# Gate spreading on one core: fp16 operands interleaved by two tokens, VectorE instructions of 2048 elements

## The chip, the cores and the metric

The kernel runs on one core of one Trainium2 chip. The metric is device microseconds from launch to end. Times of this kernel differ from run to run by some tens of microseconds in about 3,800, so each time is a median of runs, and a profiled execution is named as such.

## The reference

The model is two blocks one after the other on 512 tokens of width 1024. The first has a recurrent and convolutional mixer and then a feed-forward part with retrieved experts; the second is a two-layer network of feed-forward parts, an mLSTM mixer and an attention mixer. The change touches only the retrieval of the experts:

```python
def retrieve(xt):
    q = einsum("td,de->te", xt, w_q).reshape(PEER_BLOCK, PEER_HEADS, 2, PEER_HALF)
    s = einsum("thpc,hpkc->thpk", q, sub_keys)
    s1, i1 = top_k(s[:, :, 0], 16)
    s2, i2 = top_k(s[:, :, 1], 16)
    cand_s = (s1[..., :, None] + s2[..., None, :]).reshape(..., 256)
    cand_i = (i1[..., :, None] * 128 + i2[..., None, :]).reshape(..., 256)
    top_s, pos = top_k(cand_s, 16)
    idx = take_along_axis(cand_i, pos, axis=-1)
    gate = softmax(top_s, axis=-1)
    u, v = expert_u[idx], expert_v[idx]
    act = gelu(einsum("thkd,td->thk", u, xt))
    return einsum("thk,thkd->td", gate * act, v)
```

Each token picks 8 x 16 = 128 of 16,384 experts, and an expert's number is a pair of keys, each below 128.

## The kernel before

The first 128 tokens fetch the rows of their own experts. The other 384 tokens (DENSE) are computed against all experts, with a gate that is zero where a token did not pick an expert. For that the gates of a token, 128 numbers with two key indices each, have to be spread into a 128 x 128 matrix. This is done by matmul: with the picks on the partitions, the stationary operand has, for each key of the second index, a one where the pick has that key (`hot2`), and the moving operand the same for the first index (`hot1`) times the gate (`rows1`). The gate is split into two fp16 parts (GATE_PARTS = 2), scaled up by 2^15, whose products add up in one PSUM bank. So each token takes two fp16 matmuls of 128 x 128 by 128 columns, line 1395.

The stage is `spread_gates`. It runs 24 weight panels (SPREAD_PANELS) in turns of four (SLOTS); a panel here is a slot. In a slot TensorE first makes the panel's products for the 384 tokens in `part_products`: eight chunks, each with high and low inputs against the panel's high part (lines 292 and 293), and then eight against its low part (line 299), 24 load and matmul pairs of 384 columns. Then it spreads 16 tokens in four batches of four: 32 pairs. Before the first and the third batch it waits for `rows_ready`, before each batch for its PSUM bank (`evac`).

VectorE makes the operands for eight tokens at a time into one of two half buffers (h = 0, 1): two comparisons of the key indices with all keys (lines 1356 and 1358), a semaphore (`hot_ready`), and two multiplications by the parts of the gate (line 1362). Each is 128 x 1024 fp16. It waits for `done`, the batches that used the half buffer before. In memory the tokens are interleaved by four: element (key a, token t) of a block lies at 4 a + t, so that a VectorE operand is four tokens in a row, repeated for each key, and a matmul operand of one token is read with a step of four elements, 8 bytes.

ScalarE rounds the next panel to its high part (lines 250 and 252), applies the activation to the panel's product (line 1094), and copies each spread bank out (line 1425). GpSimd subtracts the high part from the panel to get the low part, two halves a panel (line 278). The SP queue loads panels into a ring of four, stores the activations, and stores the spread gates once in four slots. Behind the 24 slots stand four panels without spreading, and then the stage that reads the stored gates.

Of the kernel before, what the change touches and what calls it, by code (L numbers as in the profile page):

```python
# [21 lines left out]
FP = mybir.dt.float32  # L22
FR = mybir.dt.float32r
HF = mybir.dt.float16
U32 = mybir.dt.uint32
ALU = mybir.AluOpType
ACT = mybir.ActivationFunctionType
AX = mybir.AxisListType.X

P = 128  # L30
T = 512
# [10 lines left out]
HEADS, KEYS, TOPK = 8, 128, 16  # L42
# [28 lines left out]
SLOTS = 4  # L71
PANEL = DC * P
PARTS = 2
HALF = PANEL // 2
# [144 lines left out]
def low_count(p):  # L219
    return p + 1 + SLOTS  # L220
# [50 lines left out]
            split_low_panel(m, pool, i * body + (first + k), s, width)  # L271


def split_low_panel(m, pool, p, s, width=PANEL):

    for ready, done, at in ((m.half_high, m.half_low, slice(0, HALF)), (m.high, m.low, slice(HALF, width))):
        pool.wait_ge(ready, p + 1)
        m.nc.gpsimd.tensor_tensor(m.w_lo[:, s % PARTS, at], m.ring[:, s, at], m.w_hi[:, s % PARTS, at].bitcast(FP),  # L278
                                  ALU.subtract).then_inc(done, 1)


def part_products(m, pe, at, out, s, chunks, hi, lo, first, last, ready=None):
# [22 lines left out]
def n_hi(m, tokens=slice(0, T)):  # L305
    return lambda c: m.n_hi[:, c, tokens]
# [760 lines left out]
GATHERED = 128  # L1067
DENSE = T - GATHERED
# [10 lines left out]
GATE_PARTS = 2  # L1079
GATE_UP = 2.0 ** 15  # L1080
# [190 lines left out]
def spread_gates(m, io, found, picked):  # L1271
# [3 lines left out]
    nc = m.nc  # L1275
# [3 lines left out]
    TURNS = U // SLOTS  # L1279
    assert AFTER_PANELS == SLOTS  # L1280
    BATCH = 4
    BATCHES = 4
    PAIR = 2
    assert U * BATCH * BATCHES == DENSE and SPREAD_T == SLOTS * BATCH * BATCHES
    activated = m.sem("parked_activated")
    stored = [m.sem(f"parked_stored{s}") for s in range(SLOTS)]
    rows_ready = m.sem("spread_rows_ready")
    done = m.sem("spread_products")
# [6 lines left out]
    hot_ready = m.sem("spread_hot_ready")  # L1295
    count = m.const[:, COUNT:COUNT + P]
    G = io["gates"].rearrange("g p t n -> p g t n")
    with ExitStack() as ctx:
# [3 lines left out]
        total = space.take(TT, HEADS)  # L1302
        number = space.take(KEYS)

        keys16 = m.tensor("spread_keys", BATCH, P, dt=HF, ctx=ctx)
        index16 = m.tensor("spread_indices", 2, DENSE, dt=HF, ctx=ctx)
        gate16 = m.tensor("spread_gate_parts", GATE_PARTS, DENSE, dt=HF, ctx=ctx)
        hot2 = m.tensor("spread_hot2", 2, PAIR * BATCH * P, dt=HF, ctx=ctx)
        hot1 = m.tensor("spread_hot1", 2, PAIR * BATCH * P, dt=HF, ctx=ctx)
        rows1 = m.tensor("spread_rows1", 2, GATE_PARTS, PAIR * BATCH * P, dt=HF, ctx=ctx)  # L1310
        keys_by_token = keys16.rearrange("p t a -> p (t a)").rearrange("p (a t) -> p a t", t=BATCH)
        every_key = keys_by_token.unsqueeze(1).to_broadcast([P, PAIR, KEYS, BATCH])

        def by_block(flat):
            return flat.rearrange("p (b a t) -> p b a t", b=PAIR, t=BATCH)

        def tokens(row, at):
            return row[:, bass.ds(at, PAIR * BATCH)].rearrange("p (b t) -> p b t", b=PAIR).unsqueeze(2)\
                .to_broadcast([P, PAIR, KEYS, BATCH])
        with nc.Block() as block:  # L1320
            @block.vector
            def _(dve):
                dve.wait_ge(expd, 1)
                e = found[:, :, 2 * P:3 * P].rearrange("p t (h k) -> p t h k", h=HEADS)
                m.vector_order.step(dve, nc.vector.tensor_reduce(total, e, AX, ALU.add))
                m.vector_order.step(dve, nc.vector.reciprocal(total, total))
                nc.vector.tensor_tensor(e, e, total.unsqueeze(3).to_broadcast([P, TT, HEADS, TOPK]), ALU.mult)\
                  .then_inc(gated, 1)
                m.vector_order.step(dve, nc.vector.tensor_copy(
                    keys_by_token, count.unsqueeze(2).to_broadcast([P, KEYS, BATCH])))  # L1330
                own = found[0:GATHERED, 0, :]
                m.vector_order.step(dve, nc.vector.scalar_tensor_tensor(
                    out=number[0:GATHERED, :], in0=own[:, 0:P], scalar=float(KEYS), in1=own[:, P:2 * P],
                    op0=ALU.mult, op1=ALU.add))
                dve.wait_ge(gated, 1)
                for k in range(COPIES):
                    place, slots = slice(k * GATHERED, (k + 1) * GATHERED), slice(k * PICKS, (k + 1) * PICKS)
                    nc.vector.tensor_copy(picked.expert[place, :], number[0:GATHERED, slots])
                    m.vector_order.step(dve, nc.vector.tensor_copy(
                        picked.gate[place, :], own[:, 2 * P + k * PICKS:2 * P + (k + 1) * PICKS]))  # L1340
                dve.sem_inc(done, 2 * PAIR)
                dve.wait_ge(turned, 1)
                value = m.bank[6][:, GATHERED:T]
                m.vector_order.step(dve, nc.vector.tensor_scalar(gate16[:, 0, :], value, GATE_UP, None, ALU.mult))
                m.vector_order.step(dve, nc.vector.scalar_tensor_tensor(
                    out=gate16[:, 1, :], in0=value, scalar=GATE_UP, in1=gate16[:, 0, :], op0=ALU.mult, op1=ALU.subtract))
                dve.sem_inc(gt_ready, 1)
                dve.wait_ge(gt_ready, 2)
                for s in range(SLOTS):
                    dve.wait_ge(stored[s], 16 + 16 * U0 // SLOTS)  # L1350
                with dve.Fori(0, DENSE // BATCH // PAIR // 2) as i:
                    for h in range(2):
                        t0 = i * (2 * PAIR * BATCH) + h * PAIR * BATCH

                        dve.wait_ge(done, i * (2 * PAIR) + (h + 1) * PAIR)
                        nc.vector.tensor_tensor(by_block(hot2[:, h, :]), tokens(index16[:, 1, :], t0), every_key,
                                                ALU.is_equal)
                        nc.vector.tensor_tensor(by_block(hot1[:, h, :]), tokens(index16[:, 0, :], t0), every_key,
                                                ALU.is_equal).then_inc(hot_ready, 1)
                        dve.wait_ge(hot_ready, i * 2 + h + 1)  # L1360
                        for k in range(GATE_PARTS):
                            ins = nc.vector.tensor_tensor(by_block(rows1[:, h, k, :]), by_block(hot1[:, h, :]),
                                                          tokens(gate16[:, k, :], t0), ALU.mult)
                        ins.then_inc(rows_ready, 1)

            @block.gpsimd
            def _(pool):
                for h in range(2):
                    pool.sem_inc(gate_stored[h], 16)
                split_low(m, pool, U + AFTER_PANELS)  # L1370

            @block.tensor
            def _(pe):
# [8 lines left out]
                with pe.Fori(0, U // SLOTS) as i:  # L1382
                    for s in range(SLOTS):
                        pe.wait_ge(m.bank_free[s], i + (fill0 + 1))
                        part_products(m, pe, i * SLOTS + low_count(first + s), m.bank[s][:, 0:DENSE], s, DC, n_hi(m, DENSE_TOKENS), n_lo(m, DENSE_TOKENS),
                                      True, True).then_inc(m.used, 1)
                        for b in range(BATCHES):
                            k = s * BATCHES + b
                            h, place = b // PAIR, b % PAIR
                            if place == 0:  # L1390
                                pe.wait_ge(rows_ready, i * (SLOTS * BATCHES // PAIR) + k // PAIR + 1)
                            pe.wait_ge(evac, i * (SLOTS * BATCHES) + k + 1)
                            for u in range(BATCH):
                                for j in range(GATE_PARTS):
                                    ins = nc.tensor.matmul(m.bank[4 + b][:, u * P:(u + 1) * P],
                                                           by_block(hot2[:, h, :])[:, place, :, u],
                                                           by_block(rows1[:, h, j, :])[:, place, :, u],
                                                           start=(u == 0 and j == 0),
                                                           stop=(u == BATCH - 1 and j == GATE_PARTS - 1),
                                                           skip_group_check=True)  # L1400
                            ins.then_inc(done, 1)
# [6 lines left out]
            def _(act):  # L1408
# [1 line left out]
                nc.scalar.activation(e, e, ACT.Exp).then_inc(expd, 1)  # L1410
                act.wait_ge(turned, 1)
                for w in range(2):
                    ins = nc.scalar.activation(index16[:, w, :], m.bank[4 + w][:, GATHERED:T], ACT.Copy)
                ins.then_inc(gt_ready, 1)

                def turn(i, r):
# [2038 lines left out]
```

## Time and profile before

| what | value |
|---|---|
| median of 3 runs | 3786.23 us |
| the runs | 3774.37 to 3798.65 us |
| the profiled execution | 3782.49 us |
| its span, first to last instruction | 3780.7 us |
| mean granted TensorE clock | 0.97 of 2.4 GHz |
| TensorE, VectorE, ScalarE, GpSimd busy | 95%, 57%, 40%, 51% of the span |

The span lies inside the time of its execution; the rest is what stands around the instructions. A busy share is an average over all stages; the rows below are taken from the stage of the change, and a few from elsewhere where the same kind of instruction stands in another form.

### The profile page before, as it was taken

The numbers are of one execution on the slowest core, as the hardware profiler recorded it, in microseconds if no ns is written. First come the engines' busy times: TensorE is split into PE (matmuls) and PEld (weight loads), VectorE is DVE, ScalarE is ACT, GpSimd is POOL, SyncE is SP. The second block draws the span as 40 slices with busy tenths as digits, with TensorE's granted clock in tenths as the row PEclk, the third lists the DMA queues.
The fourth block names the chain that finished last, engine by engine and source line by source line (L and its number), as shares of the span: only waits on it lengthen the run. The fifth ranks groups of instructions, "written<-read, shape, count | busy, mean of one in ns | idle before, by whom it ended". The sixth has DMA issues, their size and how long they took to land. (4 is left out here: it accounts for less than half of the span.)

```text
span 3780.7 us, 50559 instructions
## 1 busy us (share of the span) xinstructions
PE 3597.0 (95%) x17260; PEld 3066.2 (81%) x17260; DVE 2138.2 (57%) x3425; ACT 1499.7 (40%) x2624; POOL 1916.7 (51%) x1466
## 2 busy tenths in 40 slices
PE   7988999899999989999999998999999999899999
PEld 5746899898999989998887765788778887567887
DVE  4875599885799977665333536433343332554330
ACT  2342455674333324354332444443234432444432
POOL 0453477345777867755544432454445544024454
PEclk9999999999999999999999998999999999799999
DMA  4202345466999979942233211223222233012233
GB/s 181 73 17 84 102 163 169 157 222 247 376 385 381 402 295 341 345 173 96 95 94 104 84 56 39 92 97 94 89 86 98 94 94 128 12 37 92 97 93 93
DMA packets 170409, 565.13 MB, mean 149 GB/s; under 512 B 15122, under 2 KB 55186, under 8 KB 152757
## 3 DMA queue, kind: packets, MB, share of 16 engines
q1 hardware_dynamic: 151860, 429.52, 33.8%
q0 software_dynamic: 18432, 134.23, 8.9%
q8 instruction: 54, 0.88, 0.1%
q14 instruction: 63, 0.51, 0.0%
HBM read 516.23 MB, written 47.45 MB: 149 GB/s over the span
## 5 line engine op out<-in xcount | busy, mean ns | idle before, releaser
L278 POOL TENSOR_TENSOR weight_low<-weight_ring,weight_high 128x512 fp32r<-128x512 f32 x1264 | 1726.0, 1387 | 1720.9 <-ACT weight_high L250 1396.5
L292 PE MATMUL banks<-normed_high,weight_high 128*128 128x512 f32 (+1 forms) x2528 | 952.9, 377 | 29.2 <-DVE normed_low L882 8.6
L293 PE MATMUL banks<-normed_low,weight_high 128*128 128x512 f32 (+1 forms) x2528 | 942.0, 373 | 0.0
L250 ACT ACTIVATE weight_high<-weight_ring 128x512 fp32r<-128x512 f32 x632 | 398.6, 631 | 1308.7 <-PE banks L299 1252.2
L299 PE MATMUL banks<-normed_high,weight_low 128*128 128x512 f32 (+1 forms) x2528 | 573.7, 368 | 5.6 <-POOL weight_low L278 5.3
L292 PEld LDWEIGHTS banks<-normed_high,weight_high 128*128 128x128 f32 x2528 | 485.4, 192 | 99.6 <-issue 26.0
L293 PEld LDWEIGHTS banks<-normed_low,weight_high 128*128 128x128 f32 x2528 | 485.1, 192 | 62.0 <-issue 2.6
L299 PEld LDWEIGHTS banks<-normed_high,weight_low 128*128 128x128 f32 x2528 | 462.9, 188 | 67.8 <-POOL weight_low L278 8.8
L252 ACT ACTIVATE weight_high<-weight_ring 128x512 fp32r<-128x512 f32 (+1 forms) x632 | 389.6, 617 | 90.2 <-PE banks L299 79.8
L2051 DVE TENSOR_TENSOR square<-square,banks 128x512 f32<-128x512 f32 x88 | 60.4, 687 | 410.0 <-PE banks L299 408.4
L292 PE MATMUL banks<-parked_high,weight_high 128*128 128x384 f32 x768 | 260.3, 339 | 20.1 <-DVE parked_low L1593 13.7
L293 PE MATMUL banks<-parked_low,weight_high 128*128 128x384 f32 x768 | 259.0, 337 | 0.0
L2073 DVE SCALAR_TENSOR_TENSOR residual<-banks,residual 128x512 f32<-128x512 f32 x32 | 22.1, 691 | 362.9 <-PE banks L299 362.9
L292 PE MATMUL banks<-hidden_high,weight_high 128*128 128x512 f32 x576 | 224.1, 389 | 0.0
L293 PE MATMUL banks<-hidden_low,weight_high 128*128 128x512 f32 x576 | 224.1, 389 | 0.0
L1535 DVE SCALAR_TENSOR_TENSOR picked_rows<-picked_rows,banks 128x1024 f32<-128x1024 f32 x128 | 155.6, 1216 | 58.5 <-DMA picked_rows<-in_expert_rows,picked_experts 58.4
L292 PE MATMUL banks<-middle_high,weight_high 128*128 128x512 f32 x448 | 179.6, 401 | 0.0
L293 PE MATMUL banks<-middle_low,weight_high 128*128 128x512 f32 x448 | 176.3, 394 | 0.0
L1541 DVE SCALAR_TENSOR_TENSOR banks<-picked_rows,picked_weight,banks 128x1024 f32<-128x1024 f32 x128 | 164.1, 1282 | 1.5 <-ACT picked_weight L1553 1.5
L292 PEld LDWEIGHTS banks<-parked_high,weight_high 128*128 128x128 f32 x768 | 146.3, 190 | 22.7 <-DVE parked_low L1593 14.7
L1524 POOL DMA_INDIRECT picked_rows<-in_expert_rows,picked_experts x128 | 132.7, 1036 | 45.3 <-DVE banks L1541 28.5
L299 PE MATMUL banks<-parked_high,weight_low 128*128 128x384 f32 x768 | 152.2, 340 | 0.0
(373 smaller groups left out, 5624.2 us busy)
## 6 DMA issues: line engine op xcount, KB each, us to landing
weight_ring<-in_experts SPq DMA_DIRECT2D x256, 512.0 KB, 6.8
weight_ring<-in_ffn_gate SPq DMA_DIRECT2D x88, 512.0 KB, 3.7
weight_ring<-in_ffn_up SPq DMA_DIRECT2D x88, 512.0 KB, 3.7
weight_ring<-in_ffn_down SPq DMA_DIRECT2D x64, 512.0 KB, 3.5
expert_gates<-spread_space SPq DMA_DIRECT2D x6, 4096.0 KB, 13.2
parked_space<-expert_gates SPq DMA_DIRECT2D x24, 768.0 KB, 10.0
parked_space<-parked_activations SPq DMA_DIRECT2D x20, 768.0 KB, 12.4
weight_ring<-in_a_w_in SPq DMA_DIRECT2D x28, 512.0 KB, 3.7
```

Of the source, the lines that this page charges most:

```text
L250: m.nc.scalar.activation(m.w_hi[:, s % PARTS, 0:HALF], m.ring[:, s, 0:HALF], ACT.Copy).then_inc(m.half_high, 1)
L252: m.nc.scalar.activation(m.w_hi[:, s % PARTS, HALF:width], m.ring[:, s, HALF:width], ACT.Copy).then_inc(m.high, 1)
L278: m.nc.gpsimd.tensor_tensor(m.w_lo[:, s % PARTS, at], m.ring[:, s, at], m.w_hi[:, s % PARTS, at].bitcast(FP), ALU.subtract).then_inc(done, 1)
L292: m.nc.tensor.matmul(out, w_hi, hi(c), start=(first and c == 0), stop=False)
L293: m.nc.tensor.matmul(out, w_hi, lo(c), start=False, stop=False)
L299: ins = m.nc.tensor.matmul(out, w_lo, hi(c), start=False, stop=(last and c == chunks - 1))
L1524: m.nc.gpsimd.indirect_dma_start(picked.rows[:, k % ROWS, :], None, io["expert_rows"], bass.IndirectOffsetOnAxis(ap=picked.expert[:, k:k + ...
L1535: m.nc.vector.scalar_tensor_tensor(out=halves[:, 0], in0=halves[:, 0], scalar=1.0, in1=picked.token, op0=ALU.mult, op1=ALU.mult, accum_out ...
L1541: m.nc.vector.scalar_tensor_tensor(out=picked.total, in0=halves[:, 1], scalar=picked.weight[:, k:k + 1], in1=picked.total, op0=ALU.mult, o ...
L2051: nc.vector.tensor_tensor(tile, tile, m.bank[2 * v + 1][:, :], ALU.mult).then_inc(product.sem, 1)
L2073: ins = nc.vector.scalar_tensor_tensor(out=x, in0=m.bank[c % 4][:, :], scalar=0.5, in1=x, op0=ALU.mult, op1=ALU.add)
```

## The change

Tokens are interleaved by two in place of four (RUN = 2): element (key a, token t) of a run lies at 2 a + t, and a run is 256 elements. The second and the first comparison of a run lie behind each other in one buffer (`hots`), as do the index rows in `index16` and the gate parts in `gate16`, in runs of two. One comparison and one multiplication of 2048 elements then serve a half buffer. The matmuls read one token with a step of two elements, 4 bytes. VectorE's loop has 6 turns of 8 half buffers in place of 24 turns of 2. The helper for the low part is split in two functions; GpSimd issues the same instructions.

```diff
+def split_low_half(m, eng, ops, p, s, half, width=PANEL):
+
+    ready, done, at = ((m.half_high, m.half_low, slice(0, HALF)), (m.high, m.low, slice(HALF, width)))[half]
+    eng.wait_ge(ready, p + 1)
+    ops.tensor_tensor(m.w_lo[:, s % PARTS, at], m.ring[:, s, at], m.w_hi[:, s % PARTS, at].bitcast(FP),
+                      ALU.subtract).then_inc(done, 1)
 def split_low_panel(m, pool, p, s, width=PANEL):
-    for ready, done, at in ((m.half_high, m.half_low, slice(0, HALF)), (m.high, m.low, slice(HALF, width))):
-        pool.wait_ge(ready, p + 1)
-        m.nc.gpsimd.tensor_tensor(m.w_lo[:, s % PARTS, at], m.ring[:, s, at], m.w_hi[:, s % PARTS, at].bitcast(FP),
-                                  ALU.subtract).then_inc(done, 1)
+    for half in range(2):
+        split_low_half(m, pool, m.nc.gpsimd, p, s, half, width)
...
+    RUN = 2
+    RUNS = PAIR * BATCH // RUN
...
-        hot2 = m.tensor("spread_hot2", 2, PAIR * BATCH * P, dt=HF, ctx=ctx)
-        hot1 = m.tensor("spread_hot1", 2, PAIR * BATCH * P, dt=HF, ctx=ctx)
-        rows1 = m.tensor("spread_rows1", 2, GATE_PARTS, PAIR * BATCH * P, dt=HF, ctx=ctx)
...
+        hots = m.tensor("spread_hot", 2, RUNS, 2, KEYS * RUN, dt=HF, ctx=ctx)
+        rows1 = m.tensor("spread_rows1", 2, RUNS, GATE_PARTS, KEYS * RUN, dt=HF, ctx=ctx)
+        keys_by_token = keys16.rearrange("p (a t) -> p a t", t=RUN)
+        every_key = keys_by_token.unsqueeze(1).to_broadcast([P, 2 * RUNS, KEYS, RUN])
...
+        def tokens(flat, at):
+            return flat[:, bass.ds(at * 2, 2 * PAIR * BATCH)].rearrange("p (b t) -> p b t", t=RUN).unsqueeze(2)\
+                .to_broadcast([P, 2 * RUNS, KEYS, RUN])
...
-                with dve.Fori(0, DENSE // BATCH // PAIR // 2) as i:
-                    for h in range(2):
-                        t0 = i * (2 * PAIR * BATCH) + h * PAIR * BATCH
-                        dve.wait_ge(done, i * (2 * PAIR) + (h + 1) * PAIR)
-                        nc.vector.tensor_tensor(by_block(hot2[:, h, :]), tokens(index16[:, 1, :], t0), every_key,
-                                                ALU.is_equal)
-                        nc.vector.tensor_tensor(by_block(hot1[:, h, :]), tokens(index16[:, 0, :], t0), every_key,
-                                                ALU.is_equal).then_inc(hot_ready, 1)
-                        dve.wait_ge(hot_ready, i * 2 + h + 1)
-                        for k in range(GATE_PARTS):
-                            ins = nc.vector.tensor_tensor(by_block(rows1[:, h, k, :]), by_block(hot1[:, h, :]),
-                                                          tokens(gate16[:, k, :], t0), ALU.mult)
-                        ins.then_inc(rows_ready, 1)
+                def batch(i, s, h):
+                    pair = s * 2 + h
+                    t0 = i * (SLOTS * 2 * PAIR * BATCH) + pair * PAIR * BATCH
+                    dve.wait_ge(done, i * (SLOTS * 2 * PAIR) + (pair + 1) * PAIR)
+                    spread = hots[:, h].rearrange("p b w n -> p (b w) n").rearrange("p c (a t) -> p c a t", t=RUN)
+                    nc.vector.tensor_tensor(spread, tokens(index16, t0), every_key, ALU.is_equal).then_inc(hot_ready, 1)
+                    dve.wait_ge(hot_ready, i * (2 * SLOTS) + pair + 1)
+                    flat = rows1[:, h].rearrange("p b k n -> p (b k) n").rearrange("p c (a t) -> p c a t", t=RUN)
+                    firsts = hots[:, h, :, 1, :].unsqueeze(2).to_broadcast([P, RUNS, GATE_PARTS, KEYS * RUN])
+                    nc.vector.tensor_tensor(flat, firsts, tokens(gate16, t0), ALU.mult).then_inc(rows_ready, 1)
...
                             for u in range(BATCH):
+                                run = (place * BATCH + u) // RUN
                                 for j in range(GATE_PARTS):
                                     ins = nc.tensor.matmul(m.bank[4 + b][:, u * P:(u + 1) * P],
-                                                           by_block(hot2[:, h, :])[:, place, :, u],
-                                                           by_block(rows1[:, h, j, :])[:, place, :, u],
+                                                           by_key(hots[:, h, run, 0, :])[:, :, u % RUN],
+                                                           by_key(rows1[:, h, run, j, :])[:, :, u % RUN],
```

## Rows read from the trace of the kernel before

**Rows 1.** The page, part 1: busy time, share of the span and instructions of each engine.

```profile
PE 3597.0 (95%) x17260; PEld 3066.2 (81%) x17260; DVE 2138.2 (57%) x3425; ACT 1499.7 (40%) x2624; POOL 1916.7 (51%) x1466
```

**Rows 2.** Busy us by stretch: length, PE, PEld, DVE, ACT, POOL, PEclk, DMA share, GB/s.

```profile
683.00:870.00 187.00, 187.00 (x1321) 182.05 (x1320) 155.89 (x185) 134.19 (x171) 75.76 (x46) 1.00 0.58 202
...
424.40:438.80 14.40, 14.29 (x129) 14.32 (x129) 10.65 (x16) 12.22 (x23) 0.00 (x0) 1.00 0.01 1
```

**Rows 3.** Groups of instructions by shape, 683 to 870 us: busy us, mean ns, idle before.

```profile
L1362 DVE TENSOR_TENSOR spread_rows<-spread_hot,spread_gate_parts 128x1024 f16<-128x1024 f16 x93 | 99.1, 1105 | 5.7
...
L1395 PE MATMUL banks<-spread_rows,spread_hot 128*128 128x128 f16 x766 | 94.7, 297 | 0.0
...
L1395 PEld LDWEIGHTS banks<-spread_rows,spread_hot 128*128 128x128 f16 x764 | 86.4, 117 | 4.9 <-issue 3.6
...
L1356 DVE TENSOR_TENSOR spread_hot<-spread_indices,spread_keys 128x1024 f16<-128x1024 f16 x46 | 31.6, 688 | 22.8 <-PE banks L1395 22.8
```

**Rows 4.** Instructions in order of time, TensorE: start us, us, engine, line, operands.

```profile
690.55 3.94 PE L1395 MATMUL banks<-spread_rows,spread_hot 128*128 128x128 f16 x32
...
697.12 1.55 PE L299 MATMUL banks<-normed_high,weight_low 128*128 128x384 f32 x8
...
698.51 3.66 PEld L1395 LDWEIGHTS banks<-spread_rows,spread_hot 128*128 128x128 f16 x32 [0.16 <-issue]
...
698.51 3.95 PE L1395 MATMUL banks<-spread_rows,spread_hot 128*128 128x128 f16 x32
...
702.17 0.21 PEld L292 LDWEIGHTS banks<-normed_high,weight_high 128*128 128x128 f32 x1
```

**Rows 5.** Waits, 683 to 870 us: us in total, times, longest.

```profile
DVE spread_hot L1356 <- PE banks L1395: 22.8, 23, 2.6
```

**Rows 6.** Instructions in order of time, VectorE, one slot.

```profile
700.75 0.69 DVE L1356 TENSOR_TENSOR spread_hot<-spread_indices,spread_keys 128x1024 f16<-128x1024 f16 x1 [0.67 <-PE banks L1395]
...
701.35 0.69 DVE L1358 TENSOR_TENSOR spread_hot<-spread_indices,spread_keys 128x1024 f16<-128x1024 f16 x1
...
702.16 1.29 DVE L1362 TENSOR_TENSOR spread_rows<-spread_hot,spread_gate_parts 128x1024 f16<-128x1024 f16 x2
...
703.37 0.68 DVE L1356 TENSOR_TENSOR spread_hot<-spread_indices,spread_keys 128x1024 f16<-128x1024 f16 x1
...
704.78 3.27 DVE L1362 TENSOR_TENSOR spread_rows<-spread_hot,spread_gate_parts 128x1024 f16<-128x1024 f16 x2
...
708.72 0.69 DVE L1356 TENSOR_TENSOR spread_hot<-spread_indices,spread_keys 128x1024 f16<-128x1024 f16 x1 [0.67 <-PE banks L1395]
```

**Rows 7.** Instructions in order of time, GpSimd, before the slots and inside one.

```profile
667.62 2.49 POOL L278 TENSOR_TENSOR weight_low<-weight_ring,weight_high 128x512 fp32r<-128x512 f32 x2 [7.62 <-POOLq L1137]
...
696.15 3.37 POOL L278 TENSOR_TENSOR weight_low<-weight_ring,weight_high 128x512 fp32r<-128x512 f32 x2 [3.77 <-ACT weight_high L250]
```

**Rows 8.** Groups of instructions by shape, whole span, VectorE.

```profile
L1232 DVE TENSOR_TENSOR route_space<-route_space 128x2048 f32<-128x2048 f32 x4 | 9.1, 2275 | 0.0
...
L1327 DVE TENSOR_TENSOR found_experts<-found_experts,spread_space 128x512 f32<-128x512 f32 x1 | 0.7, 692 | 0.0
...
L1344 DVE TENSOR_SCALAR spread_gate_parts<-banks 128x384 f16<-128x384 f32 x1 | 0.6, 558 | 1.9 <-PE banks L1378 1.9
```

**Rows 9.** Instructions in order of time, TensorE's weight loads, score products.

```profile
424.48 14.37 PEld L1167 LDWEIGHTS banks<-route_space 128*128 128x128 f32 x128 [1.43 <-issue]
...
438.77 0.19 PEld L292 LDWEIGHTS banks<-normed_high,weight_high 128*128 128x128 f32 x1
```

**Rows 10.** The chain that ended last, in order of time: two neighbouring weight panels.

```profile
3422.13 1.81 PE banks L299 x8
...
3427.57 1.81 PE banks L299 x8
```

**Rows 11.** Groups of instructions by shape, 424 to 440 us.

```profile
L1167 PEld LDWEIGHTS banks<-route_space 128*128 128x128 f32 x128 | 14.4, 192 | 1.4 <-issue 1.4
```

More of the change, by code:

```diff
@@ L1303, in spread_gates, with of_kind, by_key @@
         number = space.take(KEYS)
-        keys16 = m.tensor("spread_keys", BATCH, P, dt=HF, ctx=ctx)
-        index16 = m.tensor("spread_indices", 2, DENSE, dt=HF, ctx=ctx)
-        gate16 = m.tensor("spread_gate_parts", GATE_PARTS, DENSE, dt=HF, ctx=ctx)
-        hot2 = m.tensor("spread_hot2", 2, PAIR * BATCH * P, dt=HF, ctx=ctx)
-        hot1 = m.tensor("spread_hot1", 2, PAIR * BATCH * P, dt=HF, ctx=ctx)
-        rows1 = m.tensor("spread_rows1", 2, GATE_PARTS, PAIR * BATCH * P, dt=HF, ctx=ctx)
[L1311 to L1319, printed above, removed]
+        keys16 = m.tensor("spread_keys", RUN * P, dt=HF, ctx=ctx)
+        index16 = m.tensor("spread_indices", 2 * DENSE, dt=HF, ctx=ctx)
+        gate16 = m.tensor("spread_gate_parts", GATE_PARTS * DENSE, dt=HF, ctx=ctx)
+        hots = m.tensor("spread_hot", 2, RUNS, 2, KEYS * RUN, dt=HF, ctx=ctx)
+        rows1 = m.tensor("spread_rows1", 2, RUNS, GATE_PARTS, KEYS * RUN, dt=HF, ctx=ctx)
+        keys_by_token = keys16.rearrange("p (a t) -> p a t", t=RUN)
+        every_key = keys_by_token.unsqueeze(1).to_broadcast([P, 2 * RUNS, KEYS, RUN])
+        def of_kind(flat, w):
+            return flat.rearrange("p (n w t) -> p n w t", w=2, t=RUN)[:, :, w, :]
+        def by_key(flat):
+            return flat.rearrange("p (a t) -> p a t", t=RUN)
+        def tokens(flat, at):
+            return flat[:, bass.ds(at * 2, 2 * PAIR * BATCH)].rearrange("p (b t) -> p b t", t=RUN).unsqueeze(2)\
+                .to_broadcast([P, 2 * RUNS, KEYS, RUN])
         with nc.Block() as block:
@@ L1329, in _ @@
                 m.vector_order.step(dve, nc.vector.tensor_copy(
-                    keys_by_token, count.unsqueeze(2).to_broadcast([P, KEYS, BATCH])))
+                    keys_by_token, count.unsqueeze(2).to_broadcast([P, KEYS, RUN])))
                 own = found[0:GATHERED, 0, :]
@@ L1342, in _ @@
                 dve.wait_ge(turned, 1)
-                value = m.bank[6][:, GATHERED:T]
-                m.vector_order.step(dve, nc.vector.tensor_scalar(gate16[:, 0, :], value, GATE_UP, None, ALU.mult))
+                value = m.bank[6][:, GATHERED:T].rearrange("p (n t) -> p n t", t=RUN)
+                gate_high, gate_low = of_kind(gate16, 0), of_kind(gate16, 1)
+                m.vector_order.step(dve, nc.vector.tensor_scalar(gate_high, value, GATE_UP, None, ALU.mult))
                 m.vector_order.step(dve, nc.vector.scalar_tensor_tensor(
-                    out=gate16[:, 1, :], in0=value, scalar=GATE_UP, in1=gate16[:, 0, :], op0=ALU.mult, op1=ALU.subtract))
+                    out=gate_low, in0=value, scalar=GATE_UP, in1=gate_high, op0=ALU.mult, op1=ALU.subtract))
                 dve.sem_inc(gt_ready, 1)
@@ L1350, in _ @@
                     dve.wait_ge(stored[s], 16 + 16 * U0 // SLOTS)
-                with dve.Fori(0, DENSE // BATCH // PAIR // 2) as i:
-                    for h in range(2):
-                        t0 = i * (2 * PAIR * BATCH) + h * PAIR * BATCH
-                        dve.wait_ge(done, i * (2 * PAIR) + (h + 1) * PAIR)
-                        nc.vector.tensor_tensor(by_block(hot2[:, h, :]), tokens(index16[:, 1, :], t0), every_key,
-                                                ALU.is_equal)
-                        nc.vector.tensor_tensor(by_block(hot1[:, h, :]), tokens(index16[:, 0, :], t0), every_key,
-                                                ALU.is_equal).then_inc(hot_ready, 1)
-                        dve.wait_ge(hot_ready, i * 2 + h + 1)
-                        for k in range(GATE_PARTS):
-                            ins = nc.vector.tensor_tensor(by_block(rows1[:, h, k, :]), by_block(hot1[:, h, :]),
-                                                          tokens(gate16[:, k, :], t0), ALU.mult)
-                        ins.then_inc(rows_ready, 1)
+                def batch(i, s, h):
[8 more added lines that the diff above has]
+                    nc.vector.tensor_tensor(flat, firsts, tokens(gate16, t0), ALU.mult).then_inc(rows_ready, 1)
+                with dve.Fori(0, TURNS) as i:
+                    for s in range(SLOTS):
+                        for h in range(2):
+                            batch(i, s, h)
             @block.gpsimd
@@ L1412, in _ @@
                 for w in range(2):
-                    ins = nc.scalar.activation(index16[:, w, :], m.bank[4 + w][:, GATHERED:T], ACT.Copy)
+                    ins = nc.scalar.activation(of_kind(index16, 1 - w),
+                                               m.bank[4 + w][:, GATHERED:T].rearrange("p (n t) -> p n t", t=RUN), ACT.Copy)
                 ins.then_inc(gt_ready, 1)
```

## Prediction

> **What bounds the kernel now.** The page comes first: TensorE is busy for 95% of the span, VectorE for 57% [rows 1]. These are averages over many stages, so I then ask for the one stage that the change touches, from the first spread products at 683 us to the last at 870 us. In that window TensorE is busy for 187.00 of 187.00 us at the full granted clock, VectorE for 156 us, ScalarE for 134 us and GpSimd for 76 us [rows 2]. The groups of that window say what TensorE does there: the 768 fp16 matmuls of line 1395 (766 in the window), each with its own load of weights, beside the ordinary panel products [rows 3]. TensorE in order of time gives the period: the 32 fp16 pairs of one panel start at 690.55 and those of the next at 698.51, so one slot takes 7.96 us, and 24 slots are the stage [rows 4]. Of a slot the 32 pairs of load and matmul take 702.17 - 698.51 = 3.66 us, or 114.4 ns a pair; the 24 panel pairs take the other 4.30 us. TensorE never waits for VectorE: the waits of the stage run the other way, 22.8 us in 23 times, VectorE on the spread products [rows 5].
>
> VectorE's slot in order of time: comparison at 700.75, second at 701.35, two products at 702.16; the other half buffer at 703.37, its products at 704.78 lasting 3.27 us instead of 1.29 us; the next slot at 708.72 after 0.67 us of waiting for TensorE [rows 6]. So its own chain is 7.30 us of 7.96 us. The long pair stands where GpSimd's two low parts stand: these take 3.37 us there, and 2.49 us where VectorE does nothing of this kind [rows 7]. The two engines hold each other up: the 2.0 us by which the second pair of products is longer is their price. How close this is: the second half's rows are ready at 704.78 + 3.27 = 708.05, and TensorE wants them after 16 pairs of its next batch, at 698.51 + 7.96 + 1.83 = 708.30. A margin of 0.25 us, but nothing is lost yet.
>
> **The change, part by part.**
>
> *Merged comparisons and products.* Per half buffer, four VectorE instructions of 1024 fp16 elements become two of 2048. Their length: a two-input fp32 operation takes 692 ns for 512 elements and 2275 ns for 2048 [rows 8], so 1.031 ns an element and 164 ns fixed; an fp16 one of 1024 takes 688 ns [rows 3], so 0.51 ns an element, two at a time. 2048 fp16 elements at that rate: 164 + 1048 = 1.21 us. In today's slot, starts lie 0.60 us apart (701.35 - 700.75) where nothing is waited for, and 0.81 us across the semaphore between comparison and product (702.16 - 701.35). An undisturbed half is 703.37 - 700.75 = 2.62 us. The second is 0.13 us more than the comparison's 0.68 us, the first 0.08 us less. After: 1.21 + 0.13 = 1.34 us to the product, 1.21 - 0.08 = 1.13 us to the next comparison, 2.47 us. The disturbed half: GpSimd's work comes at the same place of the slot, and one product can wait for one low part of 1.25 us instead of two products for two: 3.7 us against 4.68 us. VectorE's chain falls from 7.30 to about 6.2 us a slot. All of it lies beside TensorE's 7.96 us, so it is worth 0: the wait for TensorE grows from 0.67 to 1.8 us. If the cover were gone, the chain would decide from 7.96 us on.
>
> *GpSimd.* It keeps all low parts; the new helper issues the same instructions and waits. Between two longer VectorE instructions its pair may take 2 x 1.25 + 2 x 1.21 = 4.9 us instead of 3.37 us. It starts at 696.15 and would end at 701.05; the panel that needs it multiplies low parts one slot after 697.12, at 705.08 [rows 4, 7]. The cover is 4 us, so 0.
>
> *Interleave of 2 instead of 4 for TensorE.* Both operands of the fp16 matmuls are read with a step of 4 bytes in place of 8. The trace has no fp16 pair with another step, so I bound it. From above: a pair with a 4-byte step at both operands, 128 x 128 by 128 columns, at the same granted clock [rows 2], is the fp32 score product: 128 pairs from 424.48 to 438.77, 111.6 ns a pair [rows 9]. From below: pairs of the rounded fp32 kind take 7.96 - 3.66 = 4.30 us for 24 at 384 columns, and 3427.57 - 3422.13 = 5.44 us for 24 at 512 columns [rows 10]; that is 1.14 us for 24 x 128 columns, 47 ns, so 128 columns extrapolate to 85 ns (from the eight low-part pairs alone, 698.51 - 697.12 = 1.39 us or 174 ns a pair [rows 4], against 227 ns at 512, to 70 ns). I take 111.6 ns, because it is the one row with this width of both operands and this step; the extrapolated pairs have a moving side long enough to hide the load. The gain: 768 x 2.8 ns = 2.1 us. Bounds: a cost of the smaller step is not excluded by a row either, but both operands at 4 bytes ran at 111.6 ns, so 0 is the other end; the gain's end at 70 ns is 768 x 44.4 ns = 34 us.
>
> The Trainium skill, "TensorE: Matmul & The Clock Gate", section Back-to-back issue gap, puts a sustained stream of load and matmul pairs at 128 columns at about 81 ns a pair. The trace has 114.4 ns; by that page the estimate of the gain is 768 x 33 = 26 us.
>
> *The start of the stage.* The two gate parts and two index rows are now written in runs of two elements: the gate parts take 558 ns each for 384 elements from PSUM [rows 8], one element at a time (384 x 1.031 + 164 = 560 ns), which a shorter run need not slow. Between 0 and 1.1 us (both doubled), once; I take 0. The key row is half as long, beside TensorE's transposes: 0. The loop is unrolled from 24 turns into 6; its waits are the same, counted in another order: 0.
>
> **Sum.** The profiled execution took 3782.5 us, 1.8 us around its span of 3780.7 us. 3782.5 - 2.1 = 3780.4 us; the median of the runs shown is 3.7 us above the profiled one, which is less than the runs differ among themselves (24 us).
>
> **Rivals.**
>
> *The fp16 pairs get faster.* For it: the step is the only thing that TensorE sees change, and the records of fp16 loads last 117 ns [rows 3] where those of the fp32 score stream last 192 ns [rows 11], so fp16 loads are not bound like those, and the 8 bytes may be what holds them. Against: the fp32 pair with the small step costs the same. If a pair falls to 70 ns, a slot falls by 1.42 us to 6.54 us, just above VectorE's 6.2 us and ScalarE's 134/187 x 7.96 = 5.7 us, so nearly all arrives: 3782.5 - 34 = 3748 us; at the middle, 92 ns, 3765 us.
>
> *The runs of two slow VectorE.* Today an operand's innermost run is four fp16 elements; after, two, which is one word read again for each of 128 keys. If the chip no longer takes two elements at a time, an instruction is the fp32 one, 2.28 us. VectorE's slot is then 4 x 2.28 + 0.1 + 1.25 = 10.5 us, or 11.7 us with a second wait for GpSimd; TensorE waits 2.5 to 3.8 us in each of 24 slots: +60 to +90 us, 3842 to 3873 us. It decides from the point where 4 x d + 1.35 passes 7.96 us, d = 1.65 us. Against it: in the 2275 ns operation (line 1232) an input word is repeated 16 times in a row and the instruction keeps its full rate, and so does the 692 ns one [rows 8]; a repeated word costs nothing there. Between the two lies a port that keeps the pairs but loses part of its rate on one-word runs: midway from 1.65 to 2.28 us an instruction is 1.96 us, a slot 4 x 1.96 + 1.35 = 9.2 us, +30 us, 3812 us.
>
> The Trainium skill, "Vector Engine (DVE) Microarchitecture Reference", section 5.2, says that a port streams at the full rate only while its elements come in runs of at least two adjacent 4-byte words, and gives 1.73 ns a column where one source hops at every element. A run of two fp16 is one word, so by that page the estimate is 1024 x 1.73 + 164 ns = 1.94 us an instruction, a slot of 9.1 us and +28 us. The repeated word of line 1232 speaks against it, as it is no hop; no row shows it in the two-at-a-time rate.
>
> **How the numbers follow.** TensorE bound, pair nearly as now: 0.60, 3780 us. Faster pairs: 0.27, 3748 to 3775 us. VectorE at one element at a time: 0.07, 3842 to 3873 us. The one-word run at a lower rate, near 3812 us: 0.06. A measurement of this kernel tells 1% (38 us) from no change. The faster pairs reach that only at their end (0.03 faster); slower comes from the one-at-a-time case and the upper part of the one-word case (0.09); the rest, 0.88, is within 1%. The range takes in the two first cases and the spread of single runs: 3746 to 3797 us, and leaves 0.13 above it.
>
> **What would show it.** In the profile after: TensorE still at 187 of 187 us, or the same share of a shorter stage; 32 fp16 loads lasting 3.57 us (70 ns a pair would be 2.2 us); VectorE instructions of 2048 at 1.21 us, not 1.9 or 2.3; VectorE waiting for TensorE some 1.8 us a slot; GpSimd's low parts up to 4.9 us a pair with nobody waiting for them. I am wrong if fp16 pairs move by more than some 10 ns, or if TensorE waits for the spread rows.

## The result, and the profile after

The changed kernel takes 3759.89 us (median of 12 runs, 3754.65 to 3772.88) against 3783.91 us before (12 runs beside them): a ratio of 0.9944 with a 95% interval of 0.9931 to 0.9956, 24 us less. That is inside the range given and under 1%, but more than ten times the 2.1 us that the sum gave. What brought it is what the first rival names: the fp16 pairs got faster.

The groups of the stage, 683 to 846 us, in the profile after (columns as in [rows 3]; PE is TensorE, PEld its weight loads, DVE VectorE, ACT ScalarE, POOL GpSimd):

```profile
L278 POOL TENSOR_TENSOR weight_low<-weight_ring,weight_high 128x512 fp32r<-128x512 f32 x46 | 89.5, 1966 | 74.1 <-ACT weight_high L250 74.1
L1372 DVE TENSOR_TENSOR spread_rows<-spread_hot,spread_gate_parts 128x2048 f16<-128x2048 f16 x47 | 77.4, 1647 | 5.8
L1368 DVE TENSOR_TENSOR spread_hot<-spread_indices,spread_keys 128x2048 f16<-128x2048 f16 x46 | 74.5, 1619 | 6.7 <-PE banks L1408 6.5
...
L1408 PE MATMUL banks<-spread_rows,spread_hot 128*128 128x128 f16 x754 | 50.3, 219 | 17.6 <-DVE spread_rows L1372 10.4 <-ACT spread_space L1439 7.0
L1408 PEld LDWEIGHTS banks<-spread_rows,spread_hot 128*128 128x128 f16 x752 | 43.2, 97 | 24.1 <-ACT spread_space L1439 14.0 <-issue 9.9
```

The same stretch as one line of busy time (columns as in [rows 2]):

```profile
683.00:846.00 163.00, 145.41 (x1316) 139.00 (x1315) 147.82 (x93) 133.28 (x172) 89.49 (x46) 1.00 0.66 232
```

Against [rows 2], TensorE no longer fills the stage: 145.4 of 163 us, 17.6 us idle, all of it ahead of the spread matmuls. The reason stands in order of time, first in the weight loads of one undisturbed slot:

```profile
709.93 1.84 PEld L1408 LDWEIGHTS banks<-spread_rows,spread_hot 128*128 128x128 f16 x32 [0.16 <-issue]
711.73 0.19 PEld L298 LDWEIGHTS banks<-normed_high,weight_high 128*128 128x128 f32 x1
```

32 pairs in 1.80 us are 56.3 ns a pair; in [rows 4] they took 3.66 us, 114.4 ns. A slot in which TensorE does not wait is now 709.94 to 716.01, 6.07 us. But in 15 of the 24 slots it waits between its two runs of 16 pairs. The start of the first and of the last slot's spread matmuls:

```profile
682.01 2.33 PE L1408 MATMUL banks<-spread_rows,spread_hot 128*128 128x128 f16 x32
...
841.50 1.09 PE L1408 MATMUL banks<-spread_rows,spread_hot 128*128 128x128 f16 x16
```

(841.50 - 682.01)/23 = 6.93 us a slot, where [rows 4] had 7.96 us. The pairs gave 768 x 58.1 ns = 44.6 us, a slot kept 1.03 us of it, 24.7 us in 24, and 20 us were given back, 17.6 us of them as the idle time above. One disturbed slot in order of time:

```profile
699.99 3.58 POOL L278 TENSOR_TENSOR weight_low<-weight_ring,weight_high 128x512 fp32r<-128x512 f32 x2 [2.21 <-ACT weight_high L250]
...
700.13 2.31 DVE L1368 TENSOR_TENSOR spread_hot<-spread_indices,spread_keys 128x2048 f16<-128x2048 f16 x1
...
701.94 1.09 PE L1408 MATMUL banks<-spread_rows,spread_hot 128*128 128x128 f16 x16
...
702.56 2.10 DVE L1372 TENSOR_TENSOR spread_rows<-spread_hot,spread_gate_parts 128x2048 f16<-128x2048 f16 x1
...
702.81 1.92 ACT L1439 ACTIVATE spread_space<-banks 128x512 f32<-128x512 f32 x2 [0.18 <-ACT spread_space L1100]
704.58 1.21 DVE L1368 TENSOR_TENSOR spread_hot<-spread_indices,spread_keys 128x2048 f16<-128x2048 f16 x1
...
704.79 1.09 PE L1408 MATMUL banks<-spread_rows,spread_hot 128*128 128x128 f16 x16 [1.75 <-ACT spread_space L1439]
...
707.05 1.22 DVE L1368 TENSOR_TENSOR spread_hot<-spread_indices,spread_keys 128x2048 f16<-128x2048 f16 x1
```

While GpSimd's two low parts run, a comparison takes 2.31 us instead of 1.22 us and a product 2.10 us; the product ends at 704.66 and only then TensorE starts its second 16 pairs, after 1.75 us of idling. The profile puts this wait down to ScalarE's copy, which ended at nearly the same time, 702.81 + 1.92 = 704.73. Which of the two it is, the list of waits cannot say (683 to 846 us; total, times, longest):

```profile
PE banks L1408 <- DVE spread_rows L1372: 10.4, 11, 1.6
...
PE banks L1408 <- ACT spread_space L1439: 7.0, 4, 1.8
DVE spread_hot L1368 <- PE banks L1408: 6.5, 8, 1.6
```

### The profile page after: what moved, and what is told of

Read it like the earlier page. It is cut to its first block and busy times, and to the rows that moved or that the text cites. A ratio compares the mean times of both kernels' runs of the same rounds, so it can differ in the third digit from the quotient of the medians.

```text
span 3758.5 us, 50331 instructions
## 1 busy us (share of the span) xinstructions
PE 3565.6 (95%) x17260; PEld 3021.7 (80%) x17260; DVE 2125.9 (57%) x3329; ACT 1499.8 (40%) x2624; POOL 1933.6 (51%) x1466
## 5 line engine op out<-in xcount | busy, mean ns | idle before, releaser
L298 PEld LDWEIGHTS banks<-parked_high,weight_high 128*128 128x128 f32 x768 | 147.1, 192 | 17.6 <-DVE parked_low L1607 11.8
```

The costliest lines, as they stand in the source:

```text
L298: m.nc.tensor.matmul(out, w_hi, hi(c), start=(first and c == 0), stop=False)
```

## The experiments

Two questions are open: which half of the change brought the gain and through which operand, and what holds the stage at 6.93 us a slot. Ratios are to the kernel before on the same chip.

### Merge alone (e1), interleave alone (e2)

```diff
e1, against the changed kernel:
-    RUN = 2
+    RUN = 4
e2, against the changed kernel (one(), tokens_of() pick the run's first or second part):
-                    nc.vector.tensor_tensor(spread, tokens(index16, t0), every_key, ALU.is_equal).then_inc(hot_ready, 1)
+                    for w in range(2):
+                        ins = nc.vector.tensor_tensor(one(hots, h, w), tokens_of(index16, t0, w), keys_of_run, ALU.is_equal)
+                    ins.then_inc(hot_ready, 1)
...
-                    nc.vector.tensor_tensor(flat, firsts, tokens(gate16, t0), ALU.mult).then_inc(rows_ready, 1)
+                    for k in range(GATE_PARTS):
+                        ins = nc.vector.tensor_tensor(one(rows1, h, k), one(hots, h, 1), tokens_of(gate16, t0, k), ALU.mult)
+                    ins.then_inc(rows_ready, 1)
```

> The merged instructions alone: the tokens stay interleaved by four, and everything else is the changed kernel. Theory A (the gain is the time of an fp16 load and matmul pair, which hangs on the step of its operands): pairs stay at 114 ns, TensorE stays busy for the whole stage, about 3784 us, ratio 1.000. Rival B (the gain comes from VectorE's longer, fewer instructions): the stage is as short as in the changed kernel, ratio 0.994.

> The interleave of two alone: VectorE makes the operands in four instructions of 1024 elements as before. Theory A: pairs of 57 ns; VectorE's own chain of 7.3 us a slot is then what bounds the slot, against 7.96 us before, so 24 x 0.66 = 16 us less than before, about 3768 us, ratio 0.996. Rival B: ratio 1.000.

Measured: e1 3787.48 us, ratio 0.9997 (0.9975 to 1.0018). e2 3766.02 us, ratio 0.9934 (0.9910 to 0.9958), as much as the whole change. The spread operands in e1 (min/median/max in ns, and who waited for them):

```profile
L1408 PEld LDWEIGHTS banks<-spread_rows,spread_hot x768: 115/117/133, 681.4 to 867.8; 128*128 128x128 f16 x192
...
  DVE spread_hot L1368: 49.7, 23
```

The load records stay at 117 ns as in [rows 3]; VectorE, with half the instructions, waits for TensorE for 49.7 us in place of 22.8 us [rows 5], and that is all that its relief buys. So there is no gain without the interleave: the merge alone is worth nothing that can be measured. In e2 VectorE's operations are as short as before, and meet GpSimd too (VectorE in order of time):

```profile
744.60 2.37 DVE L1380 TENSOR_TENSOR spread_rows<-spread_hot,spread_gate_parts 128x1024 f16<-128x1024 f16 x2
...
750.60 3.47 DVE L1376 TENSOR_TENSOR spread_hot<-spread_indices,spread_keys 128x1024 f16<-128x1024 f16 x2
```

Two products or two comparisons of 1024 take 1.29 us undisturbed; here 2.4 and 3.5 us. The times of e2 and of the changed kernel show no difference. Their profiled stages do (the spread matmuls of the kernel before, of e2 and of the changed kernel; behind the lengths in ns, the first and the last start):

```profile
L1395 PE MATMUL banks<-spread_rows,spread_hot x768: 285/298/303, 682.6 to 869.5; 128*128 128x128 f16 x192
L1417 PE MATMUL banks<-spread_rows,spread_hot x768: 217/218/233, 680.5 to 852.2; 128*128 128x128 f16 x192
L1408 PE MATMUL banks<-spread_rows,spread_hot x768: 217/218/233, 682.0 to 844.2; 128*128 128x128 f16 x192
```

From first to last they take 186.9 us before, 171.7 us in e2 and 162.2 us in the changed kernel. So of 24.7 us in the stage, 15.2 us come with the interleave alone, near the 16 us that e2's expectation gave with VectorE's chain as the new bound, and 9.5 us more when the merge joins it. Two further profiles agree: 163.2 us in the changed kernel run again (e11), and 172.8 us in e6 below, which has faster pairs without the merge. In the whole time 9.5 us are 0.25%, too little for these intervals, so there the merge's share beside the interleave is not shown.

### Which operand's step (e5, e6), and other steps (e7, e8)

```diff
e5, against the kernel before:
-                                                           by_block(hot2[:, h, :])[:, place, :, u],
+                                                           hot2[:, h, (place * BATCH + u) * P:(place * BATCH + u + 1) * P],
e6, against the kernel before:
-                                                           by_block(rows1[:, h, j, :])[:, place, :, u],
+                                                           rows1[:, h, j, (place * BATCH + u) * P:(place * BATCH + u + 1) * P],
e7, against the changed kernel (with batches of four it spreads the first four tokens of each eight twice):
-    RUN = 2
+    RUN = 8
e8, against the changed kernel:
-    RUN = 2
+    RUN = 1
```

> The kernel before, with the stationary operand of each fp16 matmul read as 128 neighbouring elements (it then holds parts of four tokens, so the spread gates are not the right ones); the moving operand keeps its step of 8 bytes. Theory E (the moving operand's step sets the pair): 114 ns a pair, 3784 us. Rival F (the load's step sets it): 57 ns a pair, and VectorE's chain of 7.3 us a slot bounds the stage, about 3766 us. Rival G (either of the two steps is enough to hold the pair): 114 ns.

> The kernel before, with the moving operand of each fp16 matmul read as 128 neighbouring elements (parts of four tokens, so the spread gates are not the right ones); the stationary operand keeps its step of 8 bytes. Theory E: 57 ns a pair, about 3766 us. Rivals F and G: 114 ns a pair, 3784 us.

> The changed kernel with the tokens interleaved by eight: both operands are read with a step of 16 bytes. If a pair's time follows the step from 8 bytes on, it is 228 ns, a slot 4.3 + 7.3 = 11.6 us, 24 x 3.65 = 88 us more than before, 3870 us. If 8 bytes is already the worst case, 114 ns and 3784 us.

> The changed kernel with the tokens not interleaved: both matmul operands are read without a step, and the innermost run of VectorE's index and gate operands is one element, repeated. TensorE: 57 ns a pair, or less if 4 bytes still cost something. VectorE: if a run of one element takes away the two elements at a time, 2.28 us an instruction, 10.5 to 11.7 us a slot, 3842 to 3873 us, which is what the prediction feared of a run of two; if not, 1.21 us and 3760 us.

One run each: e5 3786.97 us, e6 3759.10 us, e7 3927.5 us, e8 3863.19 us, the kernel before beside them 3774.04 us. The pairs, from the first load of a run of them to the load behind it. Stationary operand packed (e5):

```profile
744.51 3.58 PEld L1395 LDWEIGHTS banks<-spread_rows,spread_hot 128*128 128x128 f16 x32 [0.16 <-issue]
748.09 0.21 PEld L292 LDWEIGHTS banks<-normed_high,weight_high 128*128 128x128 f32 x1
```

Moving operand packed (e6):

```profile
747.33 0.93 PEld L1395 LDWEIGHTS banks<-spread_rows,spread_hot 128*128 128x128 f16 x16 [1.74 <-ACT spread_space L1425]
748.21 0.19 PEld L292 LDWEIGHTS banks<-normed_high,weight_high 128*128 128x128 f32 x1
```

Both at 16 bytes (e7):

```profile
750.11 7.20 PEld L1408 LDWEIGHTS banks<-spread_rows,spread_hot 128*128 128x128 f16 x32 [0.16 <-issue]
757.40 0.31 PEld L298 LDWEIGHTS banks<-normed_high,weight_high 128*128 128x128 f32 x1
```

Both packed (e8):

```profile
743.86 0.90 PEld L1408 LDWEIGHTS banks<-spread_rows,spread_hot 128*128 128x128 f16 x16 [2.46 <-ACT spread_space L1439]
744.71 0.19 PEld L298 LDWEIGHTS banks<-normed_high,weight_high 128*128 128x128 f32 x1
```

A pair takes 3.58/32 = 112 ns with the stationary operand packed, and 0.88/16 = 55 ns (e6) with the moving one packed and the stationary one still at 8 bytes. So the moving operand's step sets the time, theory E, and rivals F and G fall: up to 8 bytes, the stationary operand's step made no difference to the pair. By step of the moving operand: 53 to 55 ns at 2 bytes (e8, 0.85/16, and e6), 56 ns at 4, 112 to 114 ns at 8, 228 ns at 16 (7.29/32). Up to 4 bytes it costs next to nothing, and from there it doubles with the step. All of these are fp16, so whether bytes or elements count is not shown. e7 was expected at 3870 us and took 57 us more, most of it where the granted clock fell; that is taken up at the end.

e8 also shows what the prediction's second rival would have cost. VectorE in order of time there:

```profile
743.66 2.28 DVE L1368 TENSOR_TENSOR spread_hot<-spread_indices,spread_keys 128x2048 f16<-128x2048 f16 x1
746.06 2.29 DVE L1372 TENSOR_TENSOR spread_rows<-spread_hot,spread_gate_parts 128x2048 f16<-128x2048 f16 x1
```

A run of one element takes the two elements at a time away: 2.29 us an instruction, and 3863 us, inside the 3842 to 3873 us worked out for it. A run of two keeps the full rate, 1.22 us.

### What holds the stage now (e3, e4)

```diff
e3, against the changed kernel:
                 with dve.Fori(0, TURNS) as i:
                     for s in range(SLOTS):
+                        for half in range(2):
+                            split_low_half(m, dve, nc.vector, i * SLOTS + (first + s), s, half)
                         for h in range(2):
                             batch(i, s, h)
+                for s in range(AFTER_PANELS):
+                    for half in range(2):
+                        split_low_half(m, dve, nc.vector, first + U + s, s, half)
...
-                split_low(m, pool, U + AFTER_PANELS)
e4, against the changed kernel:
-                split_low(m, pool, U + AFTER_PANELS)
+                with pool.Fori(0, (U + AFTER_PANELS) // SLOTS) as i:
+                    for s in range(SLOTS):
+                        for ready, low in ((m.half_high, m.half_low), (m.high, m.low)):
+                            pool.wait_ge(ready, i * SLOTS + (first + s + 1))
+                            pool.sem_inc(low, 1)
```

> The changed kernel with the low parts of this stage made by VectorE in place of GpSimd (two more instructions of 0.69 us a slot, and no second engine to wait for). Theory C (what keeps the changed kernel at 6.9 us a slot is VectorE, held up by GpSimd's low parts): VectorE's slot becomes 4 x 1.21 + 2 x 0.69 + 0.1 = 6.3 us, 24 x 0.6 = 13 us less than the changed kernel, ratio 0.991. Rival D (ScalarE's copies of the spread banks bound it): nothing moves, ratio 0.994.

> The changed kernel with the subtraction of the low parts left out in this stage: GpSimd only counts, and the low parts of two panels earlier are multiplied again. Theory C: VectorE needs 4 x 1.21 + 0.1 = 5.0 us a slot and TensorE's own 6.07 us bound it, 24 x 0.85 = 20 us less than the changed kernel, ratio 0.989. Rival D: as the changed kernel, ratio 0.994.

Measured: e3 3743.81 us, ratio 0.9883 (0.9852 to 0.9913); e4 3745.82 us, ratio 0.9879 (0.9848 to 0.9910). Busy time of 683 to 823 us in e3 (columns as in [rows 2]):

```profile
683.00:823.00 140.00, 139.15 (x1271) 133.91 (x1268) 133.40 (x136) 127.80 (x164) 0.00 (x0) 1.00 0.74 262
```

and in e4, with its one long wait in 683 to 830 us:

```profile
683.00:823.00 140.00, 140.00 (x1297) 136.38 (x1295) 110.67 (x92) 129.35 (x168) 0.00 (x0) 1.00 0.75 269
```

```profile
DVE spread_hot L1368 <- PE banks L1412: 24.5, 23, 2.1
```

With no low parts on GpSimd, TensorE is busy for 139.15 of 140 us in e3 and for 140.00 in e4, where VectorE again waits for TensorE. ScalarE's copies are the same in all three kernels, and ScalarE is busier, 127.8 and 129.4 us of 140 against 114.2 us in the changed kernel: rival D falls, and the waits that the profile put down to ScalarE were VectorE's. VectorE's slot in e3, in order of time:

```profile
745.14 1.28 DVE L278 TENSOR_TENSOR weight_low<-weight_ring,weight_high 128x512 fp32r<-128x512 f32 x2
746.35 1.22 DVE L1368 TENSOR_TENSOR spread_hot<-spread_indices,spread_keys 128x2048 f16<-128x2048 f16 x1
747.68 1.22 DVE L1372 TENSOR_TENSOR spread_rows<-spread_hot,spread_gate_parts 128x2048 f16<-128x2048 f16 x1
748.83 1.22 DVE L1368 TENSOR_TENSOR spread_hot<-spread_indices,spread_keys 128x2048 f16<-128x2048 f16 x1
750.17 1.23 DVE L1372 TENSOR_TENSOR spread_rows<-spread_hot,spread_gate_parts 128x2048 f16<-128x2048 f16 x1
751.32 1.28 DVE L278 TENSOR_TENSOR weight_low<-weight_ring,weight_high 128x512 fp32r<-128x512 f32 x2
```

From low parts to low parts 6.18 us, two more instructions and yet less than the 6.93 us of the changed kernel: a half takes 0.64 us on VectorE, where GpSimd's half takes 1.97 us and the VectorE instructions beside it become 2.1 to 2.3 us long.

### The better version again, without the merge and beside the changed kernel (e9, e10, e11)

```diff
e9: the edits of e2 and of e3 together; e10: e3 again; e11: the changed kernel again
```

> Interleave of two, low parts on VectorE, and the operands made in four instructions of 1024 elements a half buffer. Undisturbed, VectorE's slot is 2 x 2.62 + 2 x 0.60 = 6.4 to 6.6 us against 6.2 us with merged instructions and 6.07 us of TensorE. Theory H (merging is worth its 0.15 us a half only where VectorE bounds the slot): 24 x 0.3 = 7 us more than the merged form, ratio 0.990 where the merged form has 0.988. Rival: merging matters nowhere, the same ratio.

> The same with merged instructions, run beside it on the same chip: ratio 0.988 as in the first measurement, VectorE 6.2 us a slot, TensorE busy for nearly the whole stage.

> The changed kernel on the same chip as the two others: ratio 0.994. Theory C: low parts on VectorE are worth 0.6 us a slot over it, 0.004 to 0.006 of the ratio.

Measured: e9 3754.85 us (3740.18 to 3762.36), ratio 0.9907 (0.9870 to 0.9943); e10 3749.01 us (3745.66 to 3750.65), ratio 0.9905 (0.9875 to 0.9936); e11 3763.22 us (3754.75 to 3781.00), ratio 0.9940 (0.9920 to 0.9959). All four runs of e10 lie below the ten of e11, 14 us apart in the median: moving the low parts to VectorE beats both kernels. VectorE in e9:

```profile
740.10 1.29 DVE L278 TENSOR_TENSOR weight_low<-weight_ring,weight_high 128x512 fp32r<-128x512 f32 x2
...
746.54 1.28 DVE L278 TENSOR_TENSOR weight_low<-weight_ring,weight_high 128x512 fp32r<-128x512 f32 x2
```

6.44 us a slot against 6.18 us, so VectorE's slot is longer by 0.26 us as theory H has it, and the two profiles' spread matmuls take 150.3 and 144.5 us from first to last. The times do not tell e9 from e10, though: the ratios are equal, and the intervals are 0.6 to 0.7% wide. Whether the merge's 6 us of the stage arrive in the whole time stays open.

## Why the prediction was right and where it was wrong

- *TensorE bounds the stage, VectorE is off the path.* Held for the kernel before: e1 takes (49.7 - 22.8)/23 = 1.2 us a slot off VectorE's chain and the time stays. It did not hold after: with faster pairs VectorE's chain bounds most slots, and there the merge, which the sum put at 0, is worth 9.5 us of the stage (e2).
- *Merged instructions of 1.21 us.* Held, 1.22 us, as did the full rate on a run of two. By the rule of adjacent words in the Trainium skill, "Vector Engine (DVE) Microarchitecture Reference", section 5.2, the estimate was 1.94 us. The trace does not agree with it: one word read again for each key kept 1.22 us. The price of the second rival was right too, as e8 shows, and it did not come.
- *The interleave is worth 2.1 us, because a pair goes from 114.4 to 111.6 ns.* This is the step that failed, and both signs that the prediction named for being wrong came: the pair moved by 58 ns, not 2.8, and TensorE waits for the spread rows. The pair went to 56.3 ns, a term of 44.6 us. The row that I preferred, the fp32 score product, has the right widths and step, but it is not of the right kind. In the same trace of before, other plain fp32 matmuls (groups of instructions, columns as in [rows 3]):

```profile
L699 PE MATMUL banks<-hybrid_space 128*128 128x512 f32 x124 | 53.9, 592 | 0.0
```

53.9 us for 124, at a granted clock of 1.00, are 435 ns for 512 columns, where the rounded kind takes 227 ns [rows 10]. So 128 plain fp32 columns take about 109 ns by themselves, an estimate in proportion to the columns, and the 111.6 ns of [rows 9] said nothing of the step. That row stood in the first trace and would have told me to set the comparison aside. The other end, extrapolated from rounded fp32 pairs to 70 ns, was too high as well.
- *The rival of faster pairs.* True in its mechanism, with 0.27 where I gave 0.60 to the wrong one. Its time of 3748 us rested on a VectorE slot of 6.2 us, with one wait for GpSimd. But a pair of 56.3 ns leaves TensorE 6.07 us a slot, less than VectorE's chain, and that chain is longer than 6.2 us: in the slot shown GpSimd lengthens two instructions in a row, by 2.0 us together and not 1.25 us, and from the comparison at 700.13 to the one at 707.05 it takes 6.92 us, close to the mean slot of 6.93 us. That is where 20 of the 44.6 us went.
- *The 81 ns of the Trainium skill.* By "TensorE: Matmul & The Clock Gate", section Back-to-back issue gap, of the Trainium skill the estimate was 26 us, near the 24 us measured. The trace does not agree with it: the pair takes 56.3 ns, and the total is near only because the waits took 20 of 44.6 us back.
- *GpSimd's cover.* Held: a pair of low parts takes 3.9 us (2 x 1966 ns) where I bounded 4.9 us, and nobody waits for it.
- *The start of the stage.* Held: the gate parts still take 0.56 us each.

The number came from the wrong case, and that the range held is in part luck. The pairs by themselves would have given 3782.5 - 44.6 = 3738 us, below its lower end of 3746 us; 20 us of waits, which the sum put at 0, brought the time back inside.

## What to carry to other kernels

Look at the step of a matmul's moving operand: in fp16, up to 4 bytes it was nearly free here, and each doubling beyond doubled the matmul, while the stationary operand's step did not matter. A row is a bound only if its instruction is of the same kind; check that it is not held by a limit of its own before taking it as the price of another. And when the bounding engine gets faster, look next at two engines that hold each other up in its shadow: here it paid to give both jobs to one of them (e10, 14 us below the changed kernel).

## What the runs showed of the hardware

The moving operand's cost by step was not expected. The Trainium skill, "SBUF — State Buffer", section Door 1: The DMA port swizzle, says that a 16-byte line needs two or more hits for the full bandwidth. A step of 8 bytes has two, and the pair takes 112 to 114 ns there against 56 ns at 4 bytes, so for the moving operand the measurement decides against it. The same page of the Trainium skill, section SBUF: two separate sides, has VectorE and GpSimd take a shared port pair for a whole instruction and block the other. The runs agree that the two hold each other up: the VectorE instruction of 1.22 us is 2.1 to 2.3 us long beside GpSimd's low parts, and 1.22 to 1.23 us throughout in e3 and e4, where GpSimd does nothing. That they do so by whole instructions no run here shows.

A second thing is the clock. In e7 TensorE's records fill the stage, yet the granted clock is lower (busy us as in [rows 2]):

```profile
690.00:1000.00 310.00, 310.00 (x1273) 245.25 (x1273) 110.08 (x90) 136.78 (x164) 78.03 (x46) 0.75 0.34 120
```

310 of 310 us busy, granted 0.75 of full speed: half of the time at the lower of its two levels, 1.2 GHz. In one slot the fp16 pairs with the 16-byte step start at 695.56. The columns are the same; the first row lies in the run of pairs, the second at its end, the third in the panel products behind it:

```profile
698.00:699.00 1.00, 1.00 (x6) 0.64 (x5) 0.00 (x0) 0.75 (x1) 0.00 (x0) 1.00 0.95 197
702.00:703.00 1.00, 1.00 (x7) 0.65 (x5) 0.23 (x1) 0.51 (x1) 0.00 (x0) 0.50 0.00 0
704.00:705.00 1.00, 1.00 (x5) 1.00 (x5) 0.88 (x2) 1.00 (x3) 0.12 (x1) 0.50 0.00 0
```

So the pairs are at 228 ns from full speed on (the step makes them so, not the clock), the clock falls while they run, and they get no slower by it. What pays is the work behind them; two panel products at either level, in order of time:

```profile
704.00 0.52 PE L299 MATMUL banks<-normed_low,weight_high 128*128 128x384 f32 x1
704.32 0.52 PE L298 MATMUL banks<-normed_high,weight_high 128*128 128x384 f32 x1
...
707.42 0.34 PE L298 MATMUL banks<-normed_high,weight_high 128*128 128x384 f32 x1
707.59 0.34 PE L299 MATMUL banks<-normed_low,weight_high 128*128 128x384 f32 x1
```

0.32 us a product and then 0.17 us. From 702.88 to 707.42 there are 14 products in 4.54 us, where 14 x 0.17 are 2.4 us: some 2 us a slot, by estimate about 50 of the 57 us by which e7 missed its expectation. At 4 and at 8 bytes the same stage was granted 1.00 (the view of 683 to 846 us above, and [rows 2]). In e8, where TensorE idles in every slot for VectorE, it lay below full speed too:

```profile
690.00:820.00 130.00, 93.11 (x656) 89.20 (x655) 127.05 (x47) 63.67 (x85) 67.14 (x24) 0.80 0.39 136
```
